# One block of two threads for block choice, sample softmax and attention, with prompt heads in pairs

## The chip, the cores and the metric

One core of one Trainium2 chip runs one program. The metric is the device time of one execution in microseconds, from its first to its last instruction with what lies around them. Engines are called PE (TensorE; PEld is its weight load), DVE (VectorE), ACT (ScalarE), POOL (GpSimd) and SP (SyncE, which here only issues DMAs).

## What is computed

A decoder of two layers works on a prompt of 512 tokens and, in the same pass, on 8 sample sequences of 4 new tokens with 4096 past positions each in a paged cache (32 pages of 128 positions per sequence). The part of a layer that the change touches is the sparse attention: 4 query heads, 2 key/value heads (KH), head width 64, and three branches (compressed, selected, window) whose outputs are weighted by gates. All data is float32. Cut from the reference:

```python
s = jnp.einsum('btkgd,bnkd->bkgtn', qg, kc) * ATT_SCALE + head_bias(rel_bias, d_cmp)
p_cmp = masked_softmax(s, d_cmp >= 0)
o_cmp = jnp.einsum('bkgtn,bnkd->btkgd', p_cmp, vc)
imp = jnp.einsum('bkgtn,nj->bktj', p_cmp, cover)
score = jnp.where(avail, imp + jnp.where(forced, FORCE, 0.0), NEG)
top_val, top_idx = lax.top_k(score, 16)
o_sel = nsa_selected(qg, k_sel, v_sel, top_idx, ...)
o_win = nsa_window(qg, kw_all, ...)
o = gates[0] * o_cmp + gates[1] * o_sel + gates[2] * o_win
```

`imp` is the importance of each block of 64 positions; `o_sel` is a softmax over the chosen blocks, `o_win` one over the last 512 positions. For the prompt every block of 64 is chosen, so that the three branches there are dense causal softmaxes over the compressed keys (31) and over up to 512 keys.

## The kernel before

The program is a loop over 2 layers (L216). A layer is a row of stages; `stage` (L151) opens a block in which every engine has its own in-order program, and ends it with a barrier of all engines. Within a block, engines wait for each other by semaphores. The order of work on each engine is the order in which the code is written; no scheduler moves anything.

After `sample_scores` (raw scores of the samples, in `p_sel`, 128 rows of sequence, head and token by 4096 positions, and `p_win`) come the three blocks of the change:

- **Block choice**, label "top" in `sample_softmax` (L1175 to L1227): gates, compressed values `vc` (16 matmuls), softmax of the compressed scores, importance, the two rounds of top 8, `block_bias`. A chain over DVE, ACT and PE.
- **Sample softmax**, label "soft" (L1229 to L1289): DVE adds `block_bias` to all of `p_sel` (L1254) and takes the row maximum (L1264), ACT takes the exponential (L1281), DVE makes diagonal matrices of gate over sum (`diag`, L1270), and PE turns the probabilities in 8 groups of 4 matmuls, two more groups for window and new tokens (L1244 to L1247); ACT and DVE copy them to `st_sel` and `st_win` in turns.
- **Attention**, `attention_outputs` (L1292 to L1508). The prompt is cut into 48 units (4 query tiles `i`, 4 heads, 3 branches). A unit is: scores (L1383), bias, maximum (L1482 to L1484), exponential (L1451), turn by `pe.transpose` (L1393), copy (L1461), values (L1407 or L1403), and on DVE the scaled sum into `o` (L1499, L1502). Its width is 31 for the compressed branch and 128(i+1) for the others. Beside the prompt unit n PE does one third of a half of a sample sequence (`sample_third`, L1353): 16 columns of weights from `st_sel`, a page of values as the moving side (L1373). A **half** is 16 pages. The buffer `vsel` holds two halves. SP loads 12 pages of each half and the 256 KB of window values (`sequence`, L1334, a loop over the 8 sequences), ACT the other 4. Page numbers are read from SBUF into registers in groups of four (L557), then each page is a DMA of 64 KB (L1330). `part` counts the halves that PE has used.

At the end PE turns `o_s` and `o`, and ACT and DVE copy them to `yT`. The next block is the gated delta rule, whose first matmul is at L1552.

## Time and profile before

| | us |
|---|---|
| median of 3 runs | 3021.0 (3011.27 to 3021.8) |
| the profiled execution | 3015.42 |
| its span, first to last instruction | 3013.5 |
| PE, PEld, DVE, ACT, POOL busy | 2706.2, 2206.2, 916.5, 578.1, 237.3 |
| mean granted TensorE clock | 0.919 of 2.4 GHz |

All durations come from the one profiled execution. A clock of 1.00 in its rows is 2.4 GHz and 0.50 is 1.2 GHz. A busy PE need not be PE at its peak: a matmul at 1.2 GHz is busy for twice as long. In each record of a matmul or weight load the first pair of numbers is rows by columns of weights; a float32 matmul shows as two records, a transpose as one.

### The profile page before, as it was taken

The numbers are of one execution on the slowest core, as the hardware profiler recorded it, in microseconds if no ns is written. First come the engines' busy times: TensorE is split into PE (matmuls) and PEld (weight loads), VectorE is DVE, ScalarE is ACT, GpSimd is POOL, SyncE is SP. The second block draws the span as 40 slices with busy tenths as digits, with TensorE's granted clock in tenths as the row PEclk, the third lists the DMA queues.
The fourth block names the chain that finished last, engine by engine and source line by source line (L and its number), as shares of the span: only waits on it lengthen the run. The fifth ranks groups of instructions, "written<-read, shape, count | busy, mean of one in ns | idle before, by whom it ended". The sixth has DMA issues, their size and how long they took to land. (4 is left out here: it accounts for less than half of the span.)

```text
span 3013.5 us, 45104 instructions
## 1 busy us (share of the span) xinstructions
PE 2706.2 (90%) x17236; PEld 2206.2 (73%) x17236; DVE 916.5 (30%) x2207; ACT 578.1 (19%) x1224; POOL 237.3 (8%) x328
## 2 busy tenths in 40 slices
PE   6996999698698999999969879978968989999997
PEld 4885887566585888888758668865757768888885
DVE  2742333443543210000118223343544322110002
ACT  0013332223310200000110223322242103000002
POOL 0500000000130100000005000000002101000000
PEclk8997999789695999999979989997987779999998
DMA  5205775242001134022042257733410021331220
GB/s 193 78 28 157 223 222 157 82 118 79 2 22 50 48 106 126 28 66 74 0 139 70 49 188 220 219 98 111 126 43 1 22 92 42 111 113 28 56 56 30
DMA packets 343596, 276.93 MB, mean 92 GB/s; under 512 B 61473, under 2 KB 339106, under 8 KB 343002
## 3 DMA queue, kind: packets, MB, share of 16 engines
q1 hardware_dynamic: 316840, 253.71, 28.6%
q10 hardware_dynamic: 26546, 20.35, 2.2%
q8 instruction: 140, 2.29, 0.3%
q14 instruction: 70, 0.57, 0.1%
HBM read 264.14 MB, written 18.17 MB: 94 GB/s over the span
## 5 line engine op out<-in xcount | busy, mean ns | idle before, releaser
L2169 PE MATMUL psum<-xT,up_ring 128*128 128x272 f32 x2048 | 470.3, 392 | 0.0
L2169 PEld LDWEIGHTS psum<-xT,up_ring 128*128 128x128 f32 x2048 | 389.1, 190 | 80.3
L2188 PE MATMUL psum<-ff,HT 128*128 128x272 f32 x1536 | 353.6, 392 | 0.0
L2188 PEld LDWEIGHTS psum<-ff,HT 128*128 128x128 f32 x1536 | 291.8, 190 | 60.2
L368 PE MATMUL psum<-xT,w_ring 128*128 128x272 f32 x1408 | 326.9, 395 | 7.8 <-PEq L161 4.0
L368 PEld LDWEIGHTS psum<-xT,w_ring 128*128 128x128 f32 x1408 | 269.3, 192 | 65.2 <-DMA w_ring<-in_w_in 4.7
L979 PE MATMUL psum<-cst,cache 128*128 128x128 f32 x1600 | 208.9, 286 | 17.8 <-DMA cache<-in_cache_nsa_kv 11.6
L979 PEld LDWEIGHTS psum<-cst,cache 128*128 128x128 f32 x1600 | 179.0, 145 | 40.4 <-DMA cache<-in_cache_nsa_kv 13.0
L2032 DVE SCALAR_TENSOR_TENSOR xT<-xT,psum 128x544 f32<-128x544 f32 (+1 forms) x42 | 24.2, 584 | 527.9 <-PE psum L2188 441.6
L1009 PEld LDWEIGHTS psum<-chunks,W 64*128 64x128 f32 x2304 | 132.8, 189 | 16.8 <-ACT st_sel L1089 11.7
L1373 PE MATMUL psum<-vsel,st_sel 128*16 128x128 f32 x1024 | 136.4, 286 | 9.2 <-DMA vsel<-in_cache_nsa_kv 9.2
L1009 PE MATMUL psum<-chunks,W 64*128 64x128 f32 (+1 forms) x2304 | 139.5, 277 | 0.0
L2234 DVE TENSOR_SCALAR ff<-psum 128x544 f32<-128x544 f32 x32 | 23.2, 724 | 378.7 <-PE psum L2169 378.7
L1373 PEld LDWEIGHTS psum<-vsel,st_sel 128*16 128x16 f32 x1024 | 97.2, 101 | 47.1 <-issue 17.6
L1009 PEld LDWEIGHTS psum<-st_sel,W 64*128 64x128 f32 x2048 | 116.8, 188 | 16.1 <-ACT chunks L1089 11.7
L2146 PE MATMUL psum<-yT,HT 128*128 128x272 f32 x512 | 121.8, 400 | 5.2 <-PEq L161 5.2
L2286 ACT ACTIVATE ln_sq<-xT 128x272 f32<-128x272 f32 x64 | 22.4, 426 | 531.1 <-DVE xT L2201 531.1
L1009 PE MATMUL psum<-st_sel,W 64*128 64x128 f32 x2048 | 122.9, 275 | 0.0
L2146 PEld LDWEIGHTS psum<-yT,HT 128*128 128x128 f32 x512 | 98.9, 194 | 26.2 <-issue 5.5
L2188 PE MATMUL psum<-ff,yT 128*128 128x272 f32 x512 | 118.0, 392 | 0.0
L1820 POOL TENSOR_TENSOR lm<-lt,cst 128x512 f32<-128x512 f32 (+1 forms) x50 | 63.7, 1277 | 647.2 <-SPq L159 572.0
L2188 PEld LDWEIGHTS psum<-ff,yT 128*128 128x128 f32 x512 | 97.3, 190 | 20.1
(423 smaller groups left out, 3160.4 us busy)
## 6 DMA issues: line engine op xcount, KB each, us to landing
cache<-in_cache_nsa_kv SPq DMA_DIRECT2D x512, 192.0 KB, 2.8
up_ring<-in_w_up SPq DMA_DIRECT2D x32, 1024.0 KB, 5.1
vsel<-in_cache_nsa_kv SPq DMA_DIRECT2D x384, 64.0 KB, 1.9
HT<-in_w_down SPq DMA_DIRECT2D x12, 2048.0 KB, 9.0
w_ring<-in_w_in SPq DMA_DIRECT2D x20, 1024.0 KB, 5.1
vsel<-in_cache_nsa_kv ACTq DMA_DIRECT2D x128, 64.0 KB, 2.2
HT<-in_w_out SPq DMA_DIRECT2D x8, 1024.0 KB, 5.9
yT<-in_w_down SPq DMA_DIRECT2D x4, 2048.0 KB, 10.3
```

The source lines that it names most:

```text
L368: last = pe.matmul(psum[0:w.shape[1], 2 * (t % 4) + h, 0:HALF], w, moving(k)[:, h * HALF:(h + 1) * HALF], start=(k == 0), stop=(k == kt - 1))
L979: last = pe.transpose(psum[:, bank, j * P:j * P + P], cache[:, u % slots, j, c * P:c * P + P], C["ident"])
L1009: last = pe.matmul(hidden(q, k, c), W1[r, c, j, :], chunks[q % 2][r, c, j, 0:n], start=(j == 0), stop=(j == 15))
L1373: last = pe.matmul(o, S.st_sel[:, half * h + t, cols], vsel[:, h, t, :], start=False, stop=(h == 1 and t == half - 1))
L1820: pool.tensor_tensor(lm[0:n, m % 2, :, 0:n], DTs(lt, q), bc_mid(C[f"level{v}"][0:n, 0:n], HEADS), ALU.mult).then_inc(s.lm, 1)
L2032: return dve.scalar_tensor_tensor(tile, tile, ALPHA, src, ALU.mult, ALU.add)
L2146: last = pe.matmul(psum[:, 2 * (t % 4) + h, 0:HALF], ring[:, (t // 2) % 3, k, (t % 2) * P:(t % 2) * P + P], yT[:, k, half_of(h)], start=(k ...
L2169: last = pe.matmul(psum[:, 2 * (t % 4) + h, 0:HALF], up_ring[:, g % 3, k, (t % 2) * P:(t % 2) * P + P], xT[:, k, half_of(h)], start=(k == ...
L2188: last = pe.matmul(psum[:, 2 * (t % 4) + h, 0:HALF], down[t % 3][:, k, :], f[:, k, half_of(h)], start=(k == 0), stop=(k == FT - 1))
L2234: dve.tensor_scalar(halves(f[:, t, :]), psum[:, 2 * (t % 4):2 * (t % 4) + 2, 0:HALF], 0.0, None, ALU.max).then_inc(s.u_rect_dve, 1)
L2286: act.activation(sq[:, k, :], xT[:, k, half_of(h)], ACT.Square).then_inc(s.squared, 1)
```

## The change

The three blocks become one, `attention`. Each engine runs two Python generators, `t` (the samples: choice, softmax, values) and `c` (the prompt), in an order written down once for all engines: four steps of `t`, then `c`, `t`, `c`, `t`, ... until `t` has had its 28 steps; three steps of `c` come after it. The steps of `t` are: four for the choice, five for `vc` and the softmax (t4 to t8), ten for the turned probabilities (t9 to t18), one for each sequence (t19 to t26), one for the end.

- Prompt units are now pairs of heads: 24 units (tile, group member g, branch), each with both key/value heads k. Their scores go to two banks from different rows of the array, DVE and ACT treat the two together, and values are written by two matmuls to PSUM partitions 0 to 63 and 64 to 127. Instead of `pe.transpose` and a scaled sum on DVE, a diagonal matrix `scale` of gate over sum (two per unit, made by DVE) is the moving side of the turning matmul; the three branches are then summed in PSUM and copied straight to `yT`. Step n of `c` holds scores of unit n, the turn of unit n-2 and values of unit n-3. Scores, turned probabilities and outputs have one PSUM buffer each where they had two.
- Sample values use 32 columns of weights and four PSUM partition ranges, page t going to range t mod 4; the table `fold` sums the four at the end.
- Values have four buffers of a half: two in `W1` (the compression weights, no longer needed), two in `p_sel` (free once its probabilities are turned). SP loads 10 pages of each half, ACT 6; page numbers are read in groups of two. The loop of SP is unrolled.
- ACT issues the 12 pages of the first two halves ahead of its first activation.

```diff
-    with stage(nc, "top", ...) as (block, s):
-    with stage(nc, "soft", ...) as (block, s):
-def attention_outputs(S, l, ctx):
-    vsel = sb("vsel", [P, 2, half, P], ctx=ctx)
-    units = [(i, h, br) for i in range(QT) for h in range(HEADS) for br in range(3)]
-        by_sp = 12
+def in_turn(order, **threads):
+    for name in order:
+        next(threads[name], None)
+    for t in threads.values():
+        for _ in t:
+            pass
+def attention_order(n_top, n_units, n_values):
+    order = ["t"] * 4
+    for k in range(n_units):
+        order += ["c"]
+        if k < n_top - 4:
+            order += ["t"]
+    return order
+def attention(S, l, ctx):
+    units = [(i, g, br) for i in range(QT) for g in range(GRP) for br in range(3)]
+    vsel = [S.W1[:, c, :, :] for c in range(2)]
+    vsel += [p_sel[:, 2048 * c:2048 * c + 2048].rearrange("p (j n) -> p j n", n=P) for c in range(2)]
+    NG = NQ + 2
+    n_top = 9 + NG + NB + 1
+    order = attention_order(n_top, N + 4, NB)
+    by_sp = 10
+        @block.sync
+            for hh in range(2 * NB):
+                b = hh // 2
+                if hh in (2, 3):
+                    sp.wait_ge(s.pt_turned, NG)
+                if hh >= 4:
+                    sp.wait_ge(s.part, hh - 3)
+                if hh % 2 == 0:
+                    if b:
+                        sp.wait_ge(s.part, 2 * b - 1)
+                    sp.dma_start(vwin[:, :, :], src[:, :, 1, :]).then_inc(s.window, 16)
+                fetch(sp, mybir.EngineType.SP, hh, 0, by_sp, pages[hh % 4])
...
+                for b in range(NB):
+                    o = [psum[32 * c:32 * c + 32, b % 3, 0:P] for c in range(4)]
...
+                        for t in range(half):
+                            last = pe.matmul(o[t % 4], pt_sel[:, half * h + t, cols], vsel[hh % 4][:, t, :], start=False,
+                                             stop=(h == 1 and t >= half - 4))
...
+            def turn(n):
+                pe.wait_ge(s.normed, 2 * n + 2)
...
+                        last = pe.matmul(psum[0:m, 5 + k, j:j + P], sc[:, n % 3, k, j:j + m], scale[:, n % 2, k, :], start=True, stop=True)
...
+            def prompt():
+                for n in range(N + 3):
+                    if n < N:
+                        scores(n)
+                    if 2 <= n < N + 2:
+                        turn(n - 2)
+                    if n >= 3:
+                        values(n - 3)
+                    yield
```

Three places show the new order. On PE, where the sample probabilities are turned; `sc` holds the prompt's exponentials, `hid` the prompt's turned probabilities. Before:

```order
L1235 MATMUL psum<-HT,q_rows 128x32
L1244 MATMUL psum<-diag,p_sel 128x128 x32
L1244 MATMUL psum<-diag,p_win 128x128 x4
L1246 MATMUL psum<-diag,p_sel 32x128
L1247 MATMUL psum<-diag,p_win 32x128
```

Now, from the first of the ten groups on:

```order
L1293 MATMUL psum<-diag,p_sel 128x128 x4
L1337 MATMUL psum<-kc,HT 128x31 x2
L1348 MATMUL psum<-scale,sc 128x128 x2
L1361 MATMUL psum<-hid,vc 64x128 x2
L1293 MATMUL psum<-diag,p_sel 128x128 x4
L1337 MATMUL psum<-HT 128x256 x2
L1348 MATMUL psum<-scale,sc 128x128 x2
L1361 MATMUL psum<-hid,kvn 64x128 x2
```

Each group of four now has a step of the prompt (scores, turn, values) between it and the next.

On SP, at the start of a sequence: first as it was.

```order
L1340 DMA vwin<-in_cache_win_kv 128x4x128
L557 TENSOR_LOAD pages
L1330 ISA
L1330 DMA vsel<-in_cache_nsa_kv 128x128
L1330 ISA
L1330 DMA vsel<-in_cache_nsa_kv 128x128
L1330 ISA
L1330 DMA vsel<-in_cache_nsa_kv 128x128
L1330 ISA
L1330 DMA vsel<-in_cache_nsa_kv 128x128
L557 TENSOR_LOAD pages
```

Now the same place reads (`W` is `W1`, the buffer of the first two halves):

```order
L1250 DMA vwin<-in_cache_win_kv 128x4x128
L557 TENSOR_LOAD pages
L1234 ISA
L1234 DMA W<-in_cache_nsa_kv 128x128
L1234 ISA
L1234 DMA W<-in_cache_nsa_kv 128x128
L557 TENSOR_LOAD pages
```

A read of page numbers stands before every second page instead of every fourth.

On ACT, at the start of the block choice, before:

```order
L1192 UNCONDITIONAL_BRANCH
L1195 ACT_TABLE_LOAD
L1195 ACTIVATE pc,stat<-pc,stat 128x255
L1198 COPY vc_s<-psum 128x512 x4
L1200 COPY pt_cmp<-psum 128x256
```

And now, with the last of six reads and of twelve pages ahead of the table load:

```order
L557 TENSOR_LOAD pages
L1234 ISA
L1234 DMA W<-in_cache_nsa_kv 128x128
L1234 ISA
L1234 DMA W<-in_cache_nsa_kv 128x128
L1391 ACT_TABLE_LOAD
L1391 ACTIVATE pc,stat<-pc,stat 128x255
L1394 ACTIVATE p_win,stat<-p_win,stat 128x544
```

The twelve page issues have moved from the start of the attention block to ahead of the first exponential of the choice.

## Rows read from the trace of the kernel before

**Rows 1.** The page's first line.
```profile
span 3013.5 us, 45104 instructions
```
**Rows 2.** Windows (stretch, length; busy PE PEld DVE ACT POOL; clock; DMA): choice, softmax, attention twice.
```profile
528.60:535.60 7.00, 4.80 (x40) 4.61 (x40) 4.50 (x19) 4.38 (x8) 0.00 (x0) 1.00 0.00 1
535.60:562.60 27.00, 11.65 (x80) 11.18 (x80) 14.97 (x20) 7.49 (x9) 0.00 (x0) 0.68 0.00 1
562.60:737.90 175.30, 159.23 (x1040) 113.65 (x1041) 77.09 (x340) 44.08 (x154) 0.00 (x0) 0.89 0.42 119
...
2047.60:2219.60 172.00, 156.05 (x1042) 112.29 (x1043) 77.18 (x340) 44.12 (x154) 0.00 (x0) 0.91 0.43 122
```
**Rows 3.** Timeline of the choice and the softmax (start us, us, engine line).
```profile
531.45 0.29 DVE L1217 TENSOR_SCALAR diag<-cst,gate 128x128 f32<-128x128 f32 x1
...
535.71 4.42 DVE L1254 TENSOR_TENSOR p_sel<-p_sel,block_bias 128x4096 f32<-128x4096 f32 x1 [0.80 <-PEq L161]
...
541.23 4.45 DVE L1264 TENSOR_REDUCE stat<-p_sel 128x1 f32<-128x4128 f32 x1
...
545.72 3.73 ACT L1281 ACTIVATE p_sel<-p_sel,stat 128x4128 f32<-128x4128 f32 x1 [11.87 <-DVE stat L1264]
```
**Rows 4.** Timeline of SP's DMA issues: one sequence of the attention.
```profile
631.75 0.39 SPq L1340 DMA_DIRECT2D vwin<-in_cache_win_kv  x1
632.81 16.80 SPq L1330 DMA_DIRECT2D vsel<-in_cache_nsa_kv  x24
650.33 0.39 SPq L1340 DMA_DIRECT2D vwin<-in_cache_win_kv  x1
```
**Rows 5.** Source lines L557 and L1330, 640 to 680 us (ns min/median/max).
```profile
L557 SPq TENSOR_LOAD <-pages x13: 296/300/308, 640.5 to 677.8; - x13
```
```profile
L1330 SPq DMA_DIRECT2D vsel<-in_cache_nsa_kv x52: 332/333/1204, 640.1 to 679.5; - x52
```
**Rows 6.** SP's waits in the attention: engine line, waited for, us, times, longest.
```profile
SPq L1340 <- PE psum L1373: 13.6, 4, 6.2
```
**Rows 7.** Timeline of ACT: table load of the choice, first page issues of the attention.
```profile
528.61 1.28 ACT L1195 ACT_TABLE_LOAD   x1 [3.44 <-PEq L161]
```
```profile
563.46 5.41 ACTq L1330 DMA_DIRECT2D vsel<-in_cache_nsa_kv  x8
```
**Rows 8.** Timeline of PE: matmuls of 32 columns to four ranges; sample values, 16 columns.
```profile
526.48 0.38 PE L1033 MATMUL psum<-cache,q_pad 128*32 128x256 f32 x1
...
527.34 0.38 PE L1033 MATMUL psum<-cache,q_pad 128*32 128x256 f32 x1
```
```profile
728.90 4.98 PE L1373 MATMUL psum<-vsel,st_sel 128*16 128x128 f32 x44
```
**Rows 9.** Timeline of PE: two small groups that follow each other in the prompt.
```profile
643.23 0.44 PE L1393 MATMUL psum<-cst,sc 128*128 128x128 f32 x2
643.59 0.29 PEld L1403 LDWEIGHTS psum<-vc,pt 31*128 31x128 f32 x2 [0.17 <-issue]
```
**Rows 10.** Groups by form in the attention (count, busy us, mean ns, idle).
```profile
L1490 DVE RECIPROCAL coef<-coef 128x1 f32<-128x1 f32 x48 | 7.9, 164 | 1.6
...
L1451 ACT ACTIVATE sc<-sc,nmax 128x512 f32<-128x512 f32 x8 | 5.8, 722 | 19.5 <-DVE nmax L1484 19.5
...
L1482 DVE TENSOR_TENSOR sc<-psum,strip 128x512 f32<-128x512 f32 x8 | 5.5, 692 | 5.7 <-PE psum L1383 5.7
...
L1461 ACT COPY pt<-psum 128x512 f32<-128x512 f32 x8 | 4.6, 571 | 2.4 <-PE psum L1393 2.4
```
**Rows 11.** Windows of 5 and 20 us, in the attention and in the gated delta block.
```profile
575.00:580.00 5.00, 5.00 (x21) 3.29 (x21) 3.13 (x18) 1.70 (x8) 0.00 (x0) 0.50 0.38 108
...
605.00:610.00 5.00, 3.28 (x14) 2.00 (x14) 0.93 (x5) 0.91 (x3) 0.00 (x0) 0.61 0.42 123
```
```profile
745.00:765.00 20.00, 6.12 (x27) 5.33 (x28) 10.17 (x25) 13.29 (x24) 0.00 (x0) 0.61 0.02 4
...
895.00:915.00 20.00, 17.91 (x57) 10.25 (x58) 7.50 (x13) 0.63 (x2) 0.30 (x1) 0.53 0.00 1
```

More of the change, by code:

```diff
@@ new lines, in scores @@
+            def scores(n):
+                i, g, br = units[n]
+                if n:
+                    pe.wait_ge(s.biased, n)
+                for k in range(KVH):
+                    r = slice(HD * k, HD * k + HD)
+                    keys = S.kc_p[r, :] if br == 0 else H(T_KV + 2 * br)[r, 0:P * (i + 1)]
+                    last = pe.matmul(psum[:, 3 + k, 0:width(n)], H(T_Q + g)[r, i * P:i * P + P], keys, start=True, stop=True)
+                last.then_inc(s.scored, 1)
+            def turn(n):
+                pe.wait_ge(s.normed, 2 * n + 2)
+                if n:
+                    pe.wait_ge(s.pt_copied, n)
+                w = width(n)
+                for k in range(KVH):
+                    for j in range(0, w, P):
+                        m = min(P, w - j)
+                        last = pe.matmul(psum[0:m, 5 + k, j:j + P], sc[:, n % 3, k, j:j + m], scale[:, n % 2, k, :], start=True, stop=True)
+                last.then_inc(s.turned, 1)
@@ new lines, in values @@
+            def values(n):
+                i, g, br = units[n]
+                pe.wait_ge(s.pt_copied, n + 1)
+                if br == 0 and n:
+                    pe.wait_ge(s.o_act, n // 3)
+                    pe.wait_ge(s.o_dve, n // 3)
+                for j in range(blocks(n)):
+                    for k in range(KVH):
+                        m = 31 if br == 0 else P
+                        w = S.vc_p[:, HD * k:HD * k + HD] if br == 0 else S.kvn[:, j, (br - 1) * P + HD * k:(br - 1) * P + HD * k + HD]
+                        last = pe.matmul(psum[HD * k:HD * k + HD, 7, 0:P], w, pt[0:m, n % 2, k, j * P:j * P + P],
+                                         start=(br == 0), stop=(br == 2 and j == i))
+                last.then_inc(s.pv, 1)
@@ L1192, in _ @@
+            def prompt():
[6 more added lines that the diff above has]
+                        values(n - 3)
+                    yield
+            in_turn(order, t=sample(), c=prompt())
         @block.scalar
         def _(act):
[L1194 to L1195 removed]
@@ new lines, in exps, with copy_turned @@
+            def exps(n):
+                act.wait_ge(s.c_maxed, n + 1)
+                for k in range(KVH):
+                    x = sc[:, n % 3, k, 0:width(n)]
+                    act.activation(x, x, ACT.Exp, bias=nmax[:, n % 4, k:k + 1], accum_out=esum[:, n, k:k + 1]).then_inc(s.c_exped, 1)
+            def copy_turned(n):
+                act.wait_ge(s.turned, n + 1)
+                if n >= 2:
+                    act.wait_ge(s.pv, n - 1)
+                w, m = (P, 31) if units[n][2] == 0 else (width(n), P)
+                act.copy(pt[0:m, n % 2, :, 0:w], psum[0:m, 5:7, 0:w]).then_inc(s.pt_copied, 1)
@@ new lines, in out, with prompt @@
+            def out(n):
+                i, g, br = units[n]
+                act.wait_ge(s.pv, n + 1)
+                act.copy(S.yT[64 * g:64 * g + 64, 4, i * P:i * P + P], psum[0:HD, 7, 0:P]).then_inc(s.o_act, 1)
+            def prompt():
+                for n in range(N + 3):
+                    if n < N:
+                        exps(n)
+                    if 2 <= n < N + 2:
+                        copy_turned(n - 2)
+                    if n >= 3 and (n - 3) % 3 == 2:
+                        out(n - 3)
+                    yield
@@ new lines, in out, with prompt @@
+            def out(n):
+                i, g, br = units[n]
+                dve.wait_ge(s.pv, n + 1)
+                dve.tensor_copy(S.yT[64 * g:64 * g + 64, 5, i * P:i * P + P], psum[HD:P, 7, 0:P]).then_inc(s.o_dve, 1)
+            def prompt():
+                for n in range(N + 3):
+                    if n < N:
+                        biased(n)
+                    if 1 <= n <= N:
+                        coefficient(n - 1)
+                    if n >= 3 and (n - 3) % 3 == 2:
+                        out(n - 3)
+                    yield
@@ L1511, in gated_delta @@
+            in_turn(order, t=sample(), c=prompt())
 def gated_delta(S, l, ctx):
```

556 lines of the change are left out of this document (259 added, 297 removed).

## The prediction, made before the changed kernel ran

> **What bounds the kernel now.** I read the page's first line for the span [rows 1], then cut the touched part of layer 0 into its three blocks with the windows view [rows 2]. Choice and softmax take 7.0 + 27.0 us with PE busy 16.5 of them at most, attention 175.3. Layer 1 has 172.0 for its attention, and for the rest I take layer 0's. So a layer spends 209.3 or 206.0 us here, 207.6 on average, and 415 of the span's 3013.5 in both. Nothing else in the program is touched.
>
> The softmax is a chain with one engine at work at a time: 4.42 us of adding, 4.45 of maximum, 3.73 of exponential [rows 3]. In the attention PE is busy 159 of 175 us [rows 2], which looks like the bound. But SP's queue is nearly as full: one sequence takes from 631.75 to 650.33, that is 18.6 us, and of these it issues without a pause but for 0.7 us at the turn of its loop [rows 4]; eight of them are 149 us. Its longest kind of wait comes to 13.6 us in all [rows 6]. So there are two bounds of about the same size, and a change that relieves PE alone runs into the other.
>
> **What goes from PE.** A record of the sample values takes 4.98 / 44 = 0.113 us [rows 8]. There are 40 matmuls, 80 records, for a sequence, 640 in a layer: 72 us. Now they go to four ranges. The nearest row is of L1033, the same 32 columns of weights, 256 wide: 16 records lie between 526.48 and 527.72 [rows 8]. One after the other they would take 16 x 0.226 = 3.6 us, and they take 1.24, or 1.07 without the last one's 0.17 of latency: 3.4 abreast. At 128 wide this gives 0.113 / 3.4 = 0.033 us, 2.7 us for a sequence, 21 for the layer, 51 saved. The other end is no overlap, 72 us again.
>
> Beside the row, the Trainium skill ("TensorE: Matmul & The Clock Gate", section "The mechanism") says that a weight load overlaps running matmuls only when the row group differs, and here all four ranges use all rows. By it, and its load time of columns over 1.2 (27 ns for 32), an estimate for a sequence is 80 x 0.14 = 11 us, still under SP's pace below, so that the sum would stay as it is. The row at 256 wide speaks for the overlap.
>
> **What SP needs.** Of the 24 pages of a sequence the row gives 16.80 us [rows 4]; six reads of page numbers at 0.30 us [rows 5] and their 0.05 around make 2.1, so a page is (16.80 + 0.25 - 2.1) / 24 = 0.62, with a rare issue of 1.2 us in it [rows 5]. The new sequence has four pages fewer (-2.5), four reads more (+1.3) and no loop turn (-0.5, what its 0.7 of pause has over the 0.2 between two pages): 18.6 - 1.7 = **16.9 us**. The four extra reads have no row of two numbers; if they cost in proportion the ten reads take 1.6 instead of 3.3 us and the pace is 15.2, if as much as for four, 16.9. I take 16.9, since a read's time looks like latency.
>
> **The new block, one after the other.** Four stretches:
>
> A, from the start to the first turned group of samples. ACT first issues 12 pages: 5.41 us for eight [rows 7] makes 8.1, with four more reads 9.4; then the table, 1.28 [rows 7], and the exponential, 0.7. DVE's third step (t2) waits for it, at 11.4. Then on DVE in its order: importance 1.7, PE's product 0.9, top 8 2.1, prompt unit 0 0.7, half of L1254 2.3, unit 1 2.0, the other half 2.3, unit 2 2.0, the maximum with its 128-column addition 4.8: 30.2. Unit 3's bias and exponentials stand ahead of the large exponential on ACT: 2.1, then 3.9 for it, 0.9 for the sum, diagonal and semaphores, and 1.9 for the prompt step that PE has ahead: **39 us**. A unit at tile 0 is an addition and a maximum over 256 columns, 0.43 each (the addition has 0.69 at 512 [rows 10], the maximum 4.45 / 4128 = 1.08 ns a column [rows 3]), and 1.1 for the coefficient: three steps like the reciprocal's 0.164 [rows 10] and two diagonals of 0.29 [rows 3].
>
> B, ten groups of turned samples, each with a prompt step (units 5 to 14). On PE: 76 records of sample turning, 56 of prompt turning (14 blocks of two heads), at 0.107 us: 14.1; scores and values two abreast, 3.9 + 3.0; and 40 changes of group. Two records take 643.59 - 643.23 = 0.36 us [rows 9] where 0.21 would be their share, so 0.15 each, 6.0. Sum 27 us at full clock, 48 at half. DVE has some 2.7 us per step beside it, also 27. I take half clock for the first 8 us (at 575, after an idle stretch, it was 0.50 with PE full [rows 11]) and full for the rest: **32 us**.
>
> C, SP. It has brought sequence 0 in A, and then waits: sequence 1 needs `p_sel` free and the window of sequence 0 used. PE's next prompt step and the first half of sequence 0 take 4 at full and 8 at half clock, I take 6. From 39 + 32 + 6 = 77 us SP issues seven sequences without a pause, 7 x 16.9 = **118**. What PE does in one, 2.7 + about 4 us (8 to 14 at half clock), DVE's 3.6 and ACT's 9.4 + 3 all fit in 16.9: this is the cover, and with it the doubled turning records (0.9 to 1.7 us a unit) and the waits of the single PSUM buffers cost nothing here. Last page landed and used: 4, at 199.
>
> D, the tail. Unit 23's scores stand behind the last sequence. Scores 1.0; bias and maximum over 1024 columns 1.22 + 1.22; two exponentials of 0.722 + 0.09 each; coefficient 1.1; turn 1.9; copy 1.0; values 1.1; copy 0.3: 10.5 us, from [rows 10] and PE's records. With the steps in between in order it is 12.5 at full clock, 19 at half. I take **14**, and 0.8 to the next block.
>
> Sum: 39 + 32 + 6 + 118 + 4 + 14 + 0.8 = 214 against 207.6, **6.4 us more in a layer, 13 in all**. The overlap frees PE, but SP stands idle from about 17 to 77 us, between its first sequence and its second, and its queue then takes the rest. On the profiled execution's 3015.4 this is 3028; the median of the runs shown lies 5.6 higher, at 3021.0, and gives **3034 us**.
>
> **Rivals.**
>
> *Full clock and cheap reads (faster).* Everything at 2.4 GHz: B 27, gate 4, tail 12.5: 205 a layer, -5 us in both. If the reads of two numbers also cost half, 7 x 1.7 = 12 less: 193, or -29 us in both: **2992**. For it: PE stays at 1.00 through most of the old attention [rows 2]. Against: it was nearly full there, and here it is not.
>
> *The clock stays at 1.2 GHz (slower).* PE waits for pages some 8 us in 17 in C and had a clock of 0.61 where it was busy 6.1 of 20 us, and 0.53 even at 17.9 of 20 [rows 11]; in the old attention one stretch with 3.28 of 5 us busy sufficed [rows 11]. Then B is 48, the gate 8, the tail 19: 237 a layer, +59 us: **3080**. With B alone half-way, 225, +35. It decides from 7.5 us a layer, the 0.5% below, and that is only 1.1 over the forecast: two more microseconds of B at half clock. The Trainium skill says the same of matmul bursts between DMA waits ("TensorE: Matmul & The Clock Gate", "Loop structure matters more than you think"); C hides it, B and D don't.
>
> *The four ranges don't run abreast.* At 0.113 a record a sequence is 9 us of PE, 18 at half clock, and with the prompt step 28: PE sets C, 7 x 11 us more a layer in the worst case, **3150 and above**; at full clock 9 + 5 stays under 16.9 and adds only 6 us at the end.
>
> *A goes wrong.* ACT's 12 issues are the one place where a thread holds up the other before B; each us there is a us of the layer. If they ran at the 16.80 / 24 = 0.70 of SP's row [rows 4] they would take 8.4, not 9.4, so this is worth 1 or 2 us.
>
> **Chances.** Forecast as written (207 to 222 a layer, 0 to +28 us) 0.40; full clock with or without cheap reads 0.27; half clock 0.25; no overlap of the four ranges 0.05; others 0.03. A measurement can tell about 0.5%, 15 us, from no change. The forecast's case lies about two thirds within it; of the full-clock case nearly all that has cheap or otherwise faster paging is beyond it. Faster by over 0.5% 0.25, within 0.34, slower 0.41. The range takes in the cheap reads below and half clock above: 2990 to 3075.
>
> **What would show it.** Right: SP's rows of `vsel` (now `W` and `p_sel`) run without a wait for seven sequences at 16 to 17 us each; its first wait ends about 77 us into the block; PE waits on pages from the second sequence on; the first turned group starts at 39. Wrong: SP waits on `part` again in C (then PE or ACT sets the pace), a pace of 15 us, ACT's first exponential well before 11 us, a clock of 1.00 or 0.50 throughout, or PE records of L1319 spaced by 0.11 us.

## The result, and the profile after

The changed kernel takes **3051.1 us** (median; 3046.4 to 3055.3) against 3018.3 us (3011.3 to 3021.8) of the kernel before on the same chip: a ratio of 1.0111, 95% interval 1.0086 to 1.0136, slower by 31 to 33 us. Forecast were 3034 us, in a range of 2990 to 3075. Of the runs below, one execution of b_read2 (5633.7 us) and one of the kernel before that was timed beside b_pack (5525.8 us) are far off all others and are left out. The profiled execution of the changed kernel is 3046.4 us long, with this span:

```profile
span 3044.6 us, 44769 instructions
```

The windows view of the new block in layer 0, cut into the forecast's stretches A, B, gate, C and tail, and then C in layer 1 (columns as in [rows 2]):

```profile
531.00:570.20 39.20, 17.45 (x96) 13.43 (x96) 24.77 (x74) 14.57 (x40) 0.00 (x0) 0.65 0.37 108
570.20:604.00 33.80, 32.84 (x216) 24.49 (x215) 21.00 (x65) 14.12 (x48) 0.00 (x0) 0.80 0.01 1
604.00:610.00 6.00, 4.69 (x92) 3.92 (x94) 3.19 (x15) 1.81 (x6) 0.00 (x0) 1.00 0.19 55
610.00:736.00 126.00, 58.87 (x726) 40.87 (x716) 19.84 (x54) 15.49 (x46) 0.00 (x0) 0.65 0.45 129
736.00:754.50 18.50, 13.66 (x140) 10.58 (x141) 5.94 (x19) 4.21 (x9) 0.00 (x0) 0.88 0.03 7
...
2100.60:2226.50 125.90, 59.59 (x724) 41.41 (x716) 19.84 (x54) 15.49 (x46) 0.00 (x0) 0.67 0.45 129
```

They add up to 223.5 us where [rows 2] has 209.3. In layer 1 the block takes 219.9 us (2025.6 to 2245.5); the same part of before runs from 2014.0 to 2219.4, 205.4 us (the prediction had 206.0, with layer 0's choice and softmax). That makes 14.2 and 14.5 us, 29 for both. The rest of the program takes 2.4 us more ahead of the first block and otherwise the same: between and behind the two blocks lie 2070.2 us in either kernel. So the loss lies in the new block, and what PE saves is seen as well: in C it is busy for 59 of 126 us. Of the 67 us in which it is idle it waits 56 for pages. PE's waits in C (who, for what, us, times, longest):

```profile
PE psum L1319 <- DMA W<-in_cache_nsa_kv: 28.3, 6, 7.0
PE psum L1319 <- DMA p_sel<-in_cache_nsa_kv: 28.0, 6, 7.7
```

That is about 8 us of wait in each of the seven sequences. The pages come late because SP issues them late. SP's timeline, sequences 1, 2 and 3 (counted from 0), which answers [rows 4]:

```profile
610.01 0.39 SPq L1250 DMA_DIRECT2D vwin<-in_cache_win_kv  x1
611.15 16.54 SPq L1234 DMA_DIRECT2D p_sel<-in_cache_nsa_kv  x20
627.94 0.38 SPq L1250 DMA_DIRECT2D vwin<-in_cache_win_kv  x1
629.08 17.02 SPq L1234 DMA_DIRECT2D W<-in_cache_nsa_kv  x20
646.34 0.38 SPq L1250 DMA_DIRECT2D vwin<-in_cache_win_kv  x1
```

From one `vwin` to the next are 17.9 and 18.4 us; over all of C it is (717.78 - 610.01) / 6 = 18.0, and SP has not one wait on another engine there. ACT's share of the pages is not what PE waits for: ACT asks for its pages of a half well ahead of SP (for the first half of sequence 4 from 641.98 us on, SP from 665.85 us on). SP's one long wait is the idle stretch between sequence 0 and 1:

```profile
SPq L1248 <- PE psum L1319: 60.7, 1, 60.7
```

Four pages fewer than before save only 0.6 us a sequence. The reason stands in the row of the page-number reads, which answers [rows 5]: in C on SP and ACT, and, as a third row, the reads of four numbers that `sample_scores` still makes in this same kernel (us 400 to 520):

```profile
L557 SPq TENSOR_LOAD <-pages x70: 468/474/487, 610.4 to 734.1; - x70
L557 ACTq TENSOR_LOAD <-pages x38: 486/494/508, 611.1 to 706.3; - x38
```
```profile
L557 SPq TENSOR_LOAD <-pages x27: 293/298/302, 401.2 to 493.9; - x27
```

A read of two numbers takes 0.474 us, one of four 0.298. **The smaller read is the dearer one**, and a sequence now has ten of them on SP (4.74 us) instead of six of the other (1.80).

### The profile page after: what moved, and what is told of

Same layout as the page of the kernel before. It is cut to its first block and busy times, and to the rows that moved or that the text cites. A ratio compares the mean times of both kernels' runs of the same rounds, so it can differ in the third digit from the quotient of the medians.

```text
span 3044.6 us, 44769 instructions
## 1 busy us (share of the span) xinstructions
PE 2620.6 (86%) x17428; PEld 2139.6 (70%) x17428; DVE 872.8 (29%) x1901; ACT 565.9 (19%) x1180; POOL 238.2 (8%) x328
## 5 line engine op out<-in xcount | busy, mean ns | idle before, releaser
L1009 PEld LDWEIGHTS psum<-chunks,W 64*128 64x128 f32 x2304 | 132.1, 189 | 16.9 <-ACT st_sel L1089 11.7
L2227 PEld LDWEIGHTS psum<-yT,HT 128*128 128x128 f32 x512 | 99.5, 195 | 26.5 <-issue 5.5
L2388 ACT ACTIVATE pos<-psum 128x544 f32<-128x544 f32 x32 | 20.0, 624 | 395.1 <-PE psum L2250 395.1
L1348 PEld LDWEIGHTS psum<-scale,sc 128*128 128x128 f32 (+1 forms) x384 | 55.8, 219 | 51.4 <-issue 37.0
```

The lines of the kernel that those rows point to most:

```text
L1009: last = pe.matmul(hidden(q, k, c), W1[r, c, j, :], chunks[q % 2][r, c, j, 0:n], start=(j == 0), stop=(j == 15))
L1348: last = pe.matmul(psum[0:m, 5 + k, j:j + P], sc[:, n % 3, k, j:j + m], scale[:, n % 2, k, :], start=True, stop=True)
L2227: last = pe.matmul(psum[:, 2 * (t % 4) + h, 0:HALF], ring[:, (t // 2) % 3, k, (t % 2) * P:(t % 2) * P + P], yT[:, k, half_of(h)], start=(k ...
L2388: act.activation(halves(pos[:, :]), psum[:, 2 * (t % 4):2 * (t % 4) + 2, 0:HALF], ACT.Relu).then_inc(s.u_rect_act, 1)
```

## The experiments

All were timed beside the kernel before on the same chip, whose median there was between 3014.6 and 3019.3 us, so that the ratios compare better than the medians. The table has the median, the ratio to before, and from SP's timeline of each profile, for layers 0 / 1, in us from the block's first DMA (`strip`): the second sequence's `vwin` (C's start; of x_early2 the third's), the pace (the mean of the sequences that follow), the last page issued and the first DMA of the next block.

| kernel | us | ratio | C starts | pace | last page | next block |
|---|---|---|---|---|---|---|
| changed | 3051.1 | 1.0111 | 79.0 / 75.0 | 18.0 / 18.0 | 204.7 / 200.9 | 223.6 / 220.0 |
| x_read5 | 3031.1 | 1.0051 | 76.5 / 78.5 | 16.2 / 16.6 | 190.1 / 194.4 | 210.3 / 213.1 |
| x_read442 | 3016.3 | 0.9989 | 77.9 / 78.6 | 15.3 / 15.2 | 184.3 / 185.0 | 203.1 / 205.2 |
| x_read244 | 3044.2 | 1.0078 | 75.3 / 75.4 | 17.6 / 17.4 | 197.8 / 197.5 | 216.8 / 216.2 |
| x_first | 3035.6 | 1.0063 | 65.3 / 66.3 | 18.2 / 18.2 | 192.5 / 193.7 | 212.7 / 211.9 |
| x_early2 | 3004.1 | 0.9951 | 71.0 / 71.6 (third) | 18.1 / 18.0 | 179.1 / 179.5 | 199.4 / 199.6 |
| x_nopack | 3071.2 | 1.0165 | 80.5 / 79.7 | 18.0 / 18.0 | 206.2 / 204.9 | 231.1 / 230.4 |
| x_fill | 3050.9 | 1.0112 | 73.9 / 72.6 | 18.0 / 18.0 | 200.1 / 198.2 | 220.8 / 217.4 |
| x_split8 | 2973.6 | 0.9858 | 74.7 / 78.3 | 12.4 / 12.7 | 161.1 / 166.7 | 178.1 / 186.2 |

The kernels named b_ are the kernel before with one thing changed; their attention alone takes, from its first DMA to the next block's, 175.3 / 171.8 us in before.

| kernel | us | ratio | 95% interval | attention |
|---|---|---|---|---|
| b_read2 | 3062.4 | 1.0141 | 1.0096 to 1.0187 | 198.6 / 198.3 |
| b_pack | 3057.2 | 1.0131 | 1.0106 to 1.0156 | 191.8 / 191.8 |
| b_fill | 3061.4 | 1.0156 | 1.0139 to 1.0173 | 193.6 / 193.2 |
| b_fill3 | 3024.3 | 1.0027 | 1.0002 to 1.0053 | 170.9 / 172.5 |
| b_8 | 3072.6 | 1.0183 | 1.0158 to 1.0209 | 204.4 / 193.9 |
| b_pack8 | 3084.1 | 1.0223 | 1.0199 to 1.0247 | 201.6 / 202.1 |

### What a read of page numbers costs

**x_read5** reads five numbers at a time on SP and three on ACT.

```diff
-            for j in range(first, first + n, 2):
-                for i, page in enumerate(page_numbers(S, kind, hh // 2, half * (hh % 2) + j, 2)):
+            gn = 5 if first == 0 else 3
+            for j in range(first, first + n, gn):
+                for i, page in enumerate(page_numbers(S, kind, hh // 2, half * (hh % 2) + j, gn)):
```

> The changed kernel with page numbers read in groups of five on SP and three on ACT, instead of two; the same pages are issued by the same engines. Theory (SP's issue queue sets stretch C, and reads of two numbers at 0.474 us, where reads of four took 0.300, are what made its pace 18.0 us a sequence and not 16.9): a sequence has 4 reads for 10, so the pace falls to about 14.5 us if a read of five costs 0.30, 15.1 if it costs 0.47; C is 7 sequences, so 20 to 25 us less in a layer, 40 to 49 in all against the changed kernel, some 3005 us. Rival (the lower clock and the waits of the single PSUM buffers set C, SP only follows): the pace stays near 18 and the time within 10 us of the changed kernel's 3051.

Only 20 us came of the 46 expected: on SP four reads take the place of ten, but a read is no longer one price. Its row for L557, SP and ACT:

```profile
L557 SPq TENSOR_LOAD <-pages x28: 517/802/1081, 605.0 to 714.2; - x28
L557 ACTq TENSOR_LOAD <-pages x25: 698/707/724, 606.3 to 691.8; - x25
```

Five numbers take 0.52 us or 1.08, three take 0.71. My theory that the number of reads decides fell with this. The new one: a whole group of four that begins at a multiple of four is cheap, all else goes number by number. **x_read442** keeps ten pages on SP but groups them 4, 4, 2 (ACT: 4, 2); **x_read244** makes the same groups in the order 2, 4, 4 (ACT: 2, 4), so that SP's fours begin at the third number of a half and ACT's at its thirteenth.

```diff
-            for j in range(first, first + n, 2):
-                for i, page in enumerate(page_numbers(S, kind, hh // 2, half * (hh % 2) + j, 2)):
+            groups = {10: (4, 4, 2), 6: (4, 2), 8: (4, 4), 12: (4, 4, 4), 4: (4,)}[n]
+            j = first
+            for gn in groups:
+                for i, page in enumerate(page_numbers(S, kind, hh // 2, half * (hh % 2) + j, gn)):
...
+                j += gn
```

> The changed kernel, but page numbers are read in groups of 4, 4 and 2 on SP and 4 and 2 on ACT, with the split of 10 and 6 pages kept. A sequence then has six reads on SP instead of ten, of which four have four numbers (0.30 us in the trace of before) and two have two (0.474 in the trace of after). Theory (a read's time hangs on how many numbers it has, and four are cheap): 4 x 0.30 + 2 x 0.474 = 2.15 us instead of 4.74, so the pace falls from 18.0 to 15.4 us and stretch C by 18 us a layer; with the same on ACT ahead of its first exponential (four reads of 0.3 or 0.5 for six of 0.49, 1.4 us) about 20 a layer, 3051 - 40 = 3011. Rival one (the reads of five gave only 16.2 because PE, ACT or the transfers set a floor there): the pace stays at 16.2 and the time at 3025 to 3031. Rival two (reads cost 0.47 in this block whatever their number): pace 16.1, 3028, and the reads' rows show it.

> The changed kernel with page numbers read in groups of 2, 4, 4 on SP and 2, 4 on ACT: the number of reads and their sizes are those of the variant with 4, 4, 2 and 4, 2, only SP's fours now start at the third number of a half instead of the first, and ACT's four at the 13th instead of the 11th. Theory (a read costs 0.30 us only when it is a whole aligned group of four, otherwise about 0.47, 0.71 and 0.94 for two, three and four numbers, one after the other): SP's fours cost 0.94, the pace is 15.4 + 4 x 0.64 = 17.9 us, and the time 3016 + 2 x 18 = about 3050, like the changed kernel's; ACT's four costs 0.30. Rival (size alone matters, and on ACT a read of four is slow for another reason): pace 15.4 and 3016 again, ACT's four again 0.94.

Both nearly as the theory had them (15.4 and 17.9): the pace fell to 15.3 us with aligned fours and went back to 17.6 when the same fours were moved by two numbers. The rows of L557, first of x_read442, then of x_read244:

```profile
L557 SPq TENSOR_LOAD <-pages x41: 294/303/482, 606.3 to 707.6; - x41
L557 ACTq TENSOR_LOAD <-pages x25: 491/502/937, 605.9 to 686.4; - x25
```
```profile
L557 SPq TENSOR_LOAD <-pages x37: 470/867/880, 608.4 to 713.9; - x37
L557 ACTq TENSOR_LOAD <-pages x26: 305/399/499, 607.5 to 700.9; - x26
```

On SP the four go from 0.30 to 0.87 us, on ACT, whose four becomes an aligned one, from 0.94 to 0.31. The pace followed SP's reads and not ACT's. A kernel otherwise like the changed one, with aligned fours, is level with before (0.9989, interval 0.9967 to 1.0011): what the changed kernel loses against before is the price of its reads. **b_read2** does the reverse, groups of two in the kernel before.

```diff
-            for j, page in enumerate(page_numbers(S, kind, b, half * h + first_page, 4)):
+            for j, page in enumerate(page_numbers(S, kind, b, half * h + first_page, 2)):
...
-                    for first_page in range(0, by_sp, 4):
+                    for first_page in range(0, by_sp, 2):
...
+                fetch(act, mybir.EngineType.Activation, part // 2, part % 2, by_sp + 2, pages_act[part % 2])
```

> The kernel before, but page numbers are read two at a time instead of four, on SP (12 reads a sequence instead of 6) and ACT (4 instead of 2). Nothing else differs. Theory (a read of two costs 0.474 us where one of four costs 0.30, and SP's queue is as full as PE there): SP needs 12 x 0.474 - 6 x 0.30 = 3.9 us more a sequence, 22.5 instead of 18.6, and an attention gets up to 31 us longer, 28 if PE's own length counts for part: 3018 + 50 to 60 = 3070 to 3080. Rival (PE alone bounds the attention of before): within 5 us of before. The read's row should show 0.47 for two in this kernel as well; if it shows 0.30 the cause is something else in the changed block.

43 us slower by the ratio, somewhat less than the 50 to 60 expected; in the profiled execution the attention is 23 and 26 us longer and SP's sequences are 22 to 25 us apart, with reads of 0.474: SP's queue was a bound of the kernel before too.

### What SP's idle stretch and ACT's pages cost

**x_first** lets SP issue all 32 pages of sequence 0, so that ACT has none ahead of its first exponential.

```diff
+                if hh < 2:
+                    fetch(sp, mybir.EngineType.SP, hh, by_sp, half - by_sp, more[hh % 4])
...
-                fetch_rest(0)
-                fetch_rest(1)
```

> The changed kernel with all 32 pages of the first sequence issued by SP, none by ACT ahead of its first exponential. Theory (in stretch A ACT's twelve issues hold up the chain of the block choice, and everything after is a chain): ACT's first exponential starts near 2 us in place of 12.1, the first turned group at about 30.5 for 39.2, and the whole layer is 8 to 9 us shorter, some 17 in all, 3034 us. Rival (SP's queue alone matters): SP then issues 12 pages more but ahead of its idle time, nothing changes, 3051.

C starts 13.7 and 8.7 us earlier, the block is 11 and 8 us shorter, 3035.6 us. ACT's twelve issues were on the path, as the forecast had it. That C starts 13.7 us earlier in layer 0, more than the 8 to 9 expected, was not taken apart. **x_early2** goes on from it: sequence 1 has buffers of its own, cut from `xT`, and SP issues all of it behind sequence 0, without the wait on `pt_turned`.

```diff
-    vsel += [p_sel[:, 2048 * c:2048 * c + 2048].rearrange("p (j n) -> p j n", n=P) for c in range(2)]
+    spare = S.xT[:, :, :].rearrange("p k n -> p (k n)")
+    vsel += [spare[:, 2048 * c:2048 * c + 2048].rearrange("p (j n) -> p j n", n=P) for c in range(2)]
...
-                if hh in (2, 3):
-                    sp.wait_ge(s.pt_turned, NG)
...
```

> The variant in which SP issues all 32 pages of sequence 0 itself, and now all 32 of sequence 1 as well: halves 2 and 3 have buffers of their own (cut from xT, whose residual is overwritten, so the output is not the reference's) and nothing waits for the probabilities to leave p_sel. ACT issues pages from sequence 2 on. This takes away SP's idle stretch between its first and second sequence. Theory (the layer is longer because SP stands idle through A and B while seven sequences of 18 us are left to it): six are left, so a layer ends one pace earlier, 18 us less than with sequence 0 alone on SP, and the time is 3036 - 36 = 3000, with some 5 us either way for the start of C. Rival (the pages of C are not what its end hangs on): no change from 3036.

3004.1 us, 31 less than x_first (36 expected). With six sequences left for SP instead of seven, the layer ends 13 and 12 us earlier, where the theory had 18; the two layers account for 25 of the 31 us. So the end of C is set by SP's queue and by the moment at which it may begin again.

**x_win** puts the window values behind the first half's pages, so that SP does not wait for the first half of the sequence before.

```diff
+                fetch(sp, mybir.EngineType.SP, hh, 0, by_sp, pages[hh % 4])
                 if hh % 2 == 0:
                     if b:
                         sp.wait_ge(s.part, 2 * b - 1)
...
-                fetch(sp, mybir.EngineType.SP, hh, 0, by_sp, pages[hh % 4])
```

> The changed kernel with the window values of a sequence asked for behind the pages of its first half instead of ahead of them. Theory: SP's second sequence now starts when p_sel is free, without PE's prompt step and the first half of sequence 0 (5.7 us between 604.3 and 610.0 in the changed kernel's trace), so the layer gets 4 to 6 us shorter, 8 to 12 in all, 3041 us. Rival (what SP gains there it loses by landing the window late): no change, 3051.

3044.2 us, ratio 1.0089 (1.0058 to 1.0119), where 3041 was expected; the block is 5.5 and 3.5 us shorter, a few us of the gate. **x_three** has this, x_first and x_read5 together.

> The three edits together: reads of five and three numbers, the first sequence's pages all by SP, the window behind the pages. If the stretches are one chain, the gains add: 22 + 8.5 + 5 = 35 us in a layer, 70 in all, 2980 us, which is faster than the kernel before (3018). If SP's queue is no longer the bound once its reads are fewer, PE with its half clock or ACT (12 issues and a prompt step in each sequence, some 13 us) sets C and part of the sum is lost: 3000 to 3020.

2998.8 us, ratio 0.9929 (0.9904 to 0.9955), faster than before, at a pace of 16.0 us. It stayed above 2980, for the price of its reads of five and three.

### What packing is worth, and what it does to the clock

**x_nopack** adds all matmuls of a sequence into one range.

```diff
-                    o = [psum[32 * c:32 * c + 32, b % 3, 0:P] for c in range(4)]
+                    o = [psum[0:32, b % 3, 0:P]] * 4
...
```

> The changed kernel, but all 40 matmuls of a sequence's values add into one range of 32 PSUM partitions instead of four, so that they run one after the other. A record then costs about 0.113 us at full clock instead of 0.031, 80 of them 9 us a sequence instead of 2.5, and 18 us at half clock. Theory (SP sets the pace of C, PE's gain is hidden): with the prompt step of 4 to 5 us PE needs 13 to 14 us of the 18 and, being fuller, keeps full clock; the pace stays 18.0 and only the last sequence shows, some 5 us a layer: 3055 to 3065. Rival (PE is the second bound right behind SP, its clock stays low): up to 28 us a sequence, 3150 and above, with SP waiting for PE in its rows.

SP's pace does not move; only the tail grows, from 19 to 25 us, and the whole to 3071 (3055 to 3065 expected; C also starts 1.5 and 4.7 us later). C, 610 to 740 us, of the changed kernel and of x_nopack:

```profile
610.00:740.00 130.00, 61.59 (x760) 42.76 (x752) 20.14 (x55) 15.49 (x46) 0.00 (x0) 0.65 0.44 126
```
```profile
610.00:740.00 130.00, 99.93 (x780) 85.08 (x778) 19.76 (x54) 15.49 (x46) 0.00 (x0) 0.89 0.44 125
```

PE has 38 us more to do, at a clock of 0.89 instead of 0.65, and SP hides all of it. In the kernel before the same packing has less cover. **b_pack** makes it alone: 32 columns, four ranges, `fold` at the end.

```diff
-                cols = slice(16 * b, 16 * b + 16)
-                o = psum[0:16, 6 + b % 2, 0:P]
+                cols = slice(32 * (b // 2), 32 * (b // 2) + 32)
+                o = [psum[32 * c:32 * c + 32, 6 + b % 2, 0:P] for c in range(4)]
...
```

> The kernel before with one part of the change alone: the sample values use 32 columns of weights and go to four PSUM partition ranges, page t to range t mod 4, and the table fold sums the four. Blocks, order and page issues are those of before. Theory (SP's queue bounds the attention of before as closely as PE does, so relief of PE gains only down to SP's pace): SP's eight sequences of 18.6 us end 149 us after the attention's start instead of 164.4 and 161.2, the 11 us behind the last page stay, so an attention takes 160 instead of 175.3 and 171.8; 13 us less a layer, 3018 - 26 = 2992. Rival one (PE alone bounds it): all of the 51 us that packing frees a layer, down to 2920. Rival two (PE does not bound it at all): 3018.

It was neither of the three: 3057.2 us, slower than before by 38. SP starts at its own pace, 19.0 us for the second and the third sequence, and then waits for PE, 21 to 28 us a sequence. PE's windows say why; before from [rows 2] has a clock of 0.89 over the attention, and b_pack from end to end of it:

```profile
567.70:759.50 191.80, 179.56 (x1049) 116.77 (x1050) 77.49 (x340) 44.45 (x154) 0.00 (x0) 0.51 0.39 109
```
```profile
570.00:590.00 20.00, 13.23 (x80) 9.13 (x80) 9.14 (x50) 5.07 (x23) 0.00 (x0) 0.50 0.67 204
590.00:610.00 20.00, 18.55 (x122) 11.68 (x122) 9.95 (x49) 4.93 (x22) 0.00 (x0) 0.50 0.44 122
610.00:630.00 20.00, 20.00 (x126) 12.93 (x122) 7.99 (x37) 4.35 (x18) 0.00 (x0) 0.50 0.46 130
```

PE is at 1.2 GHz from 570 us on, where it has little to do at first, and stays there until 750 us, though from 610 us on its records leave no gap. The kernel before begins much the same way, at a clock of 0.69 from 570 to 590 us, but is at 1.00 from 630 us on. At that clock the prompt's matmuls cost twice as much, and the 51 us that packing saves do not cover it. To see whether the clock is the whole reason I gave PE more work: **b_fill** adds 36 matmuls of 128 x 128 to a sequence of b_pack, **b_fill3** 18 of them.

```diff
+                for f in range(6):
+                    pe.matmul(psum[:, 6 + b % 2, 0:P], C["ident"], kvn[:, 0, 0:P], start=False, stop=False)
```

> The kernel before with packed sample values, plus 36 extra matmuls of 128 x 128 (C's ident times kvn) in each sequence, 6 in each third of a sequence, that add rows into the same PSUM columns, so the output is not the reference's. They cost 36 x 0.113 = 4.1 us of PE a sequence at full clock, 33 a layer, twice that at half clock. Theory (packing alone is slower only because PE then runs at 1.2 GHz for most of the attention, clock 0.52): the clock returns to 0.85 or more, and with 18 us a layer less work than before's the attention takes 160 to 175 us, 2995 to 3020 in all, against 3057 without the extra work. Rival (the clock is no cause, or does not return: packed matmuls hold something else up): the extra work comes on top, at half clock 66 us a layer, 3120 to 3190.

> The kernel before with packed sample values and 18 extra matmuls of 128 x 128 a sequence (3 in each third) instead of 36; they add rows into the same PSUM columns, so the output is not the reference's. By the trace of the variant with 36, whose 192 records took 25.7 us at full clock, they cost 18 x 0.27 = 4.8 us a sequence, 38 a layer. Theory (the clock is the whole reason): it stays near 1.00, and the 193 us of attention with 36 extra matmuls become 193 - 38 = 155, which SP's pace of 18.6 to 19 lets come down to 160 to 165: 20 to 30 us a layer less than packed values alone (191.8), 2995 to 3010 in all, faster than the kernel before in spite of the extra work. Rival (the clock falls again with less extra work): 192 us an attention or more at a clock near 0.5, 3057 and above. Rival two (the clock is full but packed matmuls hold the prompt's chain up): clock 1.00 and still above 180 us an attention.

The windows of b_fill from end to end, then of b_fill3:

```profile
562.60:756.20 193.60, 182.76 (x1625) 142.36 (x1626) 77.13 (x340) 46.68 (x154) 0.00 (x0) 0.96 0.38 109
```
```profile
565.90:736.80 170.90, 158.11 (x1337) 114.95 (x1338) 77.18 (x340) 44.53 (x154) 0.00 (x0) 0.89 0.43 123
```

b_fill brought the clock back to 0.96, and 77 us of extra work (36 x 0.268 us in eight sequences; the extra records alone keep PE busy for 78.3 us) made an attention only 2 us longer. I had counted one record for a matmul where there are two, so that the added work was twice as large as meant, and the time as such fits neither end. b_fill3 is the clearer one: 38 us of extra work in each layer at full clock (48.4 us in the trace, where a part of it ran at half), and yet 33 us **less** in all than b_pack. The clock is the cause of b_pack's loss. It did not get faster than the kernel before, as I had expected: until the clock rises (0.57 from 600 to 620 us) SP waits for PE as well. In layer 0 only the fourth to the sixth sequence have a pace of 18.2 to 18.5; the seventh takes 21.0 again.

**x_fill** puts 24 extra matmuls of 128 x 256 into stretch A of the changed kernel.

```diff
+                    if 2 <= n < 5:
+                        pe.wait_ge(s.ptc_copied, 1)
+                        for f in range(8):
+                            pe.matmul(psum[:, 1, 2 * P:4 * P], C["ident"], S.kvn[:, 0, :], start=True, stop=True)
```

> The changed kernel with 24 extra matmuls of 128 x 256 (C's ident times kvn, into a bank that nothing reads then) in stretch A, 8 behind the scores of prompt units 2, 3 and 4, so that PE is less idle ahead of B. Theory (B took 33.8 us at a clock of 0.80 where full clock needs 27, because PE came to it from a stretch with 17.5 us of work in 39): the clock of B rises to 1.00 and B falls to 27 to 28 us in layer 0 and by 3 us in layer 1, A grows by 1 to 3 us; 3051 - 5 to 8 in all. Rival (the extra work does not raise the clock, or the chain through DVE and ACT sets B): B stays, A grows by 3 to 5 us, 3055 to 3060.

B then runs at full clock (to compare with 0.80 above; the row covers 26 of B's 28 us):

```profile
574.00:600.00 26.00, 25.00 (x202) 19.16 (x200) 20.14 (x68) 13.35 (x49) 0.00 (x0) 1.00 0.01 2
```

In layer 0 the ninth turned group follows the first by 24.6 us instead of 30.1, and A is only 0.5 us longer. C starts 5 and 2 us earlier, about as the theory had it, the block ends 3 us earlier, and in the whole time (ratio 1.0112, interval 1.0095 to 1.0129) that can't be seen. Ahead of C the half clock costs the changed kernel some 3 us a layer.

### Sharing the pages evenly

**x_split8** gives SP and ACT 8 pages of each half, in aligned fours; **y_8** adds the edits of x_first and x_win. **b_8** and **b_pack8** do the same to the kernel before and to b_pack.

```diff
-    by_sp = 10
+    by_sp = 8
...
```

> The changed kernel, SP and ACT with 8 pages of each half each, in aligned reads of four; ACT then issues 16 pages ahead of its first exponential. SP needs about 12 us a sequence. Theory (C hangs on SP's queue alone, A on ACT's pages ahead of the first exponential): pace 12.5 to 13 as in the variant with all edits, C 7 x 5.3 = 37 us a layer shorter, A 16 x 0.60 + 4 x 0.35 = 11 against 9.5 us, 1.5 longer: 3051 - 2 x 35 = 2980. Rival (without the early first sequence ACT falls behind): 3000 and above.

> The changed kernel with sequence 0 issued by SP alone, the window values behind the first half's pages, aligned reads of four, and 8 pages of each half on SP and 8 on ACT. SP needs about 12 us a sequence, ACT 11 + 3 for its activations + 1 of copies. Theory (only issue on the queues sets the pace of C): pace 14 to 15, second sequence at 68 us, last page at 160, next block at 180 us: 13 us a layer less than the variant with reads of five and three, 2999 - 26 = 2973. Rival (ACT, whose issues stand between its prompt steps and behind waits for PE, becomes the bound with twice the pages of before's): pace 17 or more, 3000 and above.

> The kernel before with one number changed: SP issues 8 pages of each half, ACT 8, in aligned reads of four; sample values as before, in one range. SP needs 12.7 us a sequence instead of 18.6. Theory (in the attention of before SP's queue and PE are bounds of about the same size; PE is busy 159 and 156 of 175 and 172 us at a clock of 0.89 and 0.91): relief of SP gains only the 16 us a layer that PE is idle, and less for what ACT's eight extra issues a sequence hold up, 5 us each, on ACT which DVE and PE wait for: 3000 to 3018. Rival (ACT's issues stand in the chain of the prompt units, and every one delays PE): slower, 3040 to 3100, as packed values with this split were slower than packed values alone by 27 us.

> The same as the kernel before with packed sample values, and SP issues 8 pages of each half instead of 12, ACT 8 instead of 4, all read in aligned groups of four. SP then needs 16 x 0.60 + 4 x 0.35 + 1.7 = 12.7 us a sequence, ACT 11 beside 3 to 5 of copies and exponentials. Theory (with PE relieved, SP's issue is the only bound left until about 14 us a sequence): pace 14 to 15, an attention 125 to 135 us instead of 175, 2930 to 2945 in all. Rival (the chain of a prompt unit through PE, DVE and ACT, or the two buffers whose pages must land before the next are asked for, sets a pace of 17 to 18 us): 2975 to 2992.

x_split8 takes 2973.6 us (0.9858, 0.9842 to 0.9875), and **y_8 takes 2942.5 us**, a ratio of 0.9743 (0.9717 to 0.9768): the fastest of all, 2.6% under the kernel before and 30 us under what was expected of it. Its pace is 12.4 / 12.2 us, where 14 to 15 was expected; C starts at 69.1 / 68.0, the next block at 167.1 / 164.4. SP's timeline in C:

```profile
618.61 0.38 SPq L1254 DMA_DIRECT2D vwin<-in_cache_win_kv  x1
619.58 4.73 SPq L1236 DMA_DIRECT2D W<-in_cache_nsa_kv  x8
624.90 5.31 SPq L1236 DMA_DIRECT2D p_sel<-in_cache_nsa_kv  x8
630.40 0.38 SPq L1254 DMA_DIRECT2D vwin<-in_cache_win_kv  x1
```

In the old blocks the same split loses, against both theories: b_8 is 1.8% slower than the kernel before, and b_pack8 is 2.2% slower than before and 27 us slower than b_pack. ACT's idle time ahead of its exponentials in the first attention, of before and then of b_8, points to the reason ("issue" is time in which it waited for nothing that the profile shows; its DMA issues lie in it); in the last row PE waits for ACT:

```profile
ACT sc L1451 <- issue: 27.7, 12, 3.2
```
```profile
ACT sc L1452 <- issue: 62.1, 11, 12.2
...
PEld psum L1393 <- ACT sc L1452: 25.2, 15, 10.9
```

There ACT's issues stand between the exponentials of 48 prompt units on which PE waits (9.1 us in before, 25.2 here). In the changed kernel PE is idle for half of C, and the pace of 12.4 us in x_split8 shows that ACT's further issues do not hold C up there. b_pack8 has the clock of b_pack (0.51) besides; how its 27 us over b_pack divide I did not take apart.

## Why the prediction was right and wrong

- **What bounds the kernel** (PE, with SP right behind): the SP part is shown by b_read2, 43 us slower; that PE bounds it as well rests on its busy time, and no run relieved PE at an unchanged clock. That relief of PE "runs into" SP is what C shows in the changed kernel.
- **A, 39 us**: 39.2 and 39.3. ACT's twelve pages took 9.50 us (9.4), but the first of them is issued 1.3 us after the block's start, for which the sum had no term; the first exponential began at 12.1 us and ended at 12.7 (11.4). The rest of A took 26.5 us instead of 27.6, so that the agreement to 0.2 us is in part luck:

```profile
532.29 9.50 ACTq L1234 DMA_DIRECT2D W<-in_cache_nsa_kv  x12
541.82 1.28 ACT L1391 ACT_TABLE_LOAD   x1 [14.22 <-issue]
```

- **B, 32 us**: 33.8 at a clock of 0.80, and 30.0 at 0.94 in layer 1. The choice of a quarter of B at half clock was near; x_fill shows the full clock and what it gives.
- **Gate, SP's wait ends at 77**: 79.0 and 75.0.
- **Four ranges abreast, 0.033 us a record**: shown, at full clock by this row of the changed kernel's first sequence (2.01 us, less 0.17 of latency, over 62 records is 0.030), so the row at 256 wide was the right one to go by. By the Trainium skill's rule on row groups ("TensorE: Matmul & The Clock Gate", section "The mechanism") the estimate was 0.14; the trace does not agree with it here.

```profile
608.64 2.01 PE L1319 MATMUL psum<-W,st_sel 128*32 128x128 f32 x62
```

- **C, 7 x 16.9 = 118 us**: 125.7 us, seven times 18.0. **This is the step that failed**, in both layers: 8 us each, 15 to 16 in all. The forecast was 13 us more than before and the profiled executions differ by 31; of the 18 between, the 2.4 ahead of the first block, where nothing was changed, have no cause that the runs show. I had no row of a read of two numbers and bounded it by "in proportion" (0.15 us) and "as much as for four" (0.300), and took the upper bound as the dear end. It measured 0.474, outside both: 10 x 0.174 = 1.7 us a sequence. The page itself came out a little cheaper than my 0.62 (the row of 16.54 us has nine of the ten reads in it: (16.54 - 9 x 0.52) / 20 = 0.59 us), which gave 0.6 back. Over seven sequences in both layers the reads cost 24 us more than forecast, and the pages gave 9 back. My bounds had assumed that less data can't take longer.
- **Landing, tail, next block, 18.8 us**: 18.8 (735.7 to 754.5) and 19.0.
- **The rivals.** Cheap reads: the opposite. Half clock throughout: not here (0.65 to 1.00, and C hides it), but in b_pack, where nothing hides it, it decides the result. One sum of that rival was wrong: B alone half-way between 32 and 48 us makes 222 us a layer and 29 us more, not 225 and 35. Slower was the likeliest direction by this sum; what it missed is the reads' price.

The sum of the steps with the measured pace is 39 + 32 + 6 + 126 + 4 + 14 + 0.8 = 222 us; measured are 223.5 and 219.9.

## What to carry to other kernels

When an engine's work is cut, look at the queue that feeds it and at when that queue may start: here both the gain of packing and the loss were decided on SP, by ten register reads a sequence and an idle stretch of 60 us. Read small tables in whole aligned groups, and bound a cost without a row on both sides of its neighbours, not between them. Work taken from TensorE can lower its clock, and if it then stands on the path at half clock the kernel gets slower; a trace of the granted clock before and after tells.

## What the runs showed of the hardware

- **Register reads** (`TENSOR_LOAD` of page numbers from SBUF): four numbers beginning at a multiple of four 0.300 us on SP and 0.31 on ACT; two 0.474 and 0.494; three 0.707 (ACT); four that begin elsewhere 0.87 and 0.94; five 0.52 when the first four are an aligned group, else 1.08. The Trainium skill ("Runtime: NRT & Kernel Launch", section "Instruction fetch mechanics") gives some 200 ns a register, even in bulk, for loads that the same page describes as made from HBM; the numbers here lie in SBUF. The unaligned reads agree roughly (0.87 / 4 = 0.22); the aligned four at 0.30 do not, and for them the measurement decides.
- **The clock** can stay at 1.2 GHz in a stretch in which PE's records leave no gap: 0.50 from 610 to 750 us in b_pack. With work added it is 1.00 from 590 to 750 us in b_fill.
- **Packed matmuls** of 32 columns by 128 run at 0.030 us a record in four column ranges although all use the same rows.
